# First norm's squares on GpSimd and ScalarE, added on VectorE, and matmuls of constants ahead of the first weights

### What does this kernel compute?

```python
def rmsnorm(x, g):
    xf = x.astype(jnp.float32)
    y = xf * lax.rsqrt(jnp.mean(xf * xf, axis=-1, keepdims=True) + EPS)
    return y.astype(x.dtype) * g

def swiglu(h, w_gu, w_down):
    gu = h @ w_gu
    g, u = gu[..., :D_FF], gu[..., D_FF:]
    return (jax.nn.silu(g) * u) @ w_down

# first_block, opening line of each of its two layers; D_FF = 2816
x = x + 0.5 * swiglu(rmsnorm(x, ffn1_norm[l]), ffn1_w_gu[l], ffn1_w_down[l])
```

### What does the change do?

GpSimd squares x tiles 0 to 3 and ScalarE tiles 4 to 7, each into a buffer of its own (`hid` tiles 16 to 23). VectorE adds them up in `sumsq`: additions 1 and 2 behind the low parts of tiles 2 and 3, additions 3 to 7 behind those of tiles 6 and 7. ScalarE waits for x itself and raises `x_upd`, where GpSimd did. TensorE multiplies the identity 12 times with 256 columns of constants, into a bank that is overwritten later, as soon as the constants are there. GpSimd's additions for the first norm are gone; the other norms are as before.

```diff
--- before.py
+++ after.py
@@ -225,6 +225,7 @@
         sumsq2 = tmp[:, 2, :]
         sumsq, rms_r, up_r = tmp[:, 0, :], tmp[:, 1, :], tmp[:, 2, :]
         squares = [tmp[:, 3 + b, :] for b in range(3)]
+        first_squares = [hid[:, 16 + k, :] for k in range(KD)]
         last_squares = squares + [tmp[:, 2, :]]
         vt = [d2[:, 8 + 3 * b:11 + 3 * b, :].rearrange("p a b -> p (a b)").rearrange(
             "p (t c) -> p t c", t=NT) for b in range(2)]
@@ -573,6 +574,8 @@
             pe.sem_inc(ring_free, 2)
             pe.sem_inc(wdr_free, 2)
             pe.wait_ge(cst_in, 16)
+            for _ in range(12):
+                mm(psum[:, 3, 0:2 * P], ident, cst[:, 0:2 * P], True, True)
             pe.wait_ge(cstb_in, 16)
 
             def row_sums(i, bank):
@@ -1474,14 +1477,18 @@
                     square(m, nxt.i)
 
             for half in range(2):
-                for k in range(4 * half, 4 * half + 2):
-                    high(k, 0, STAGES[0].gain)
-                split_first(0, half, 2 * KD * P)
-                for k in range(4 * half + 2, 4 * half + 4):
-                    high(k, 0, STAGES[0].gain)
+                for c in (2 * half, 2 * half + 1):
+                    act.wait_ge(x_in[c], 16)
+                    act.sem_inc(x_upd, 2)
+                    for k in (2 * c, 2 * c + 1):
+                        high(k, 0, STAGES[0].gain)
+                    if c == 2 * half:
+                        split_first(0, half, 2 * KD * P)
+            act.sem_inc(sq_ready, 4)
+            for k in range(4, KD):
+                act.wait_ge(x_upd, k + 1)
+                nc.scalar.activation(first_squares[k], x[:, k, :], ACT.Square).then_inc(sq_ready, 1)
             act.wait_ge(cst_in, 16)
-            for k in range(KD):
-                square(k, 0)
             act.dma_start(cst[:, C_COS:C_W], t_in["cst"][:, C_COS:C_W]).then_inc(rope_in, 16)
             act.dma_start(g2s[:, :], t_in["g2s"]).then_inc(g2s_in, 16)
             for l in range(LAYERS):
@@ -1947,12 +1954,25 @@
                         low_h(m - 1, nxt.i, nxt.gain)
                 low_h(KD - 1, nxt.i, nxt.gain)
 
+            def add_first_square(k):
+
+                if k < 4:
+                    dve.wait_ge(gstep, k + 1)
+                else:
+                    dve.wait_ge(sq_ready, k + 1)
+                if k > 1:
+                    dve.wait_ge(sq_added, k - 1)
+                nc.vector.tensor_tensor(sumsq, first_squares[0] if k == 1 else sumsq, first_squares[k], ALU.add)\
+                    .then_inc(sq_added, 1)
+
             for half in range(2):
                 for k in range(4 * half, 4 * half + 2):
                     low_h(k, 0, STAGES[0].gain)
                 low_first(0, half, 2 * KD * P)
                 for k in range(4 * half + 2, 4 * half + 4):
                     low_h(k, 0, STAGES[0].gain)
+                for k in ((1, 2), (3, 4, 5, 6, 7))[half]:
+                    add_first_square(k)
             for l in range(LAYERS):
                 n0 = l * LAYER_ITEMS
                 swiglu(2 * l, n0, 3 * l, 4, STAGES[3 * l + 1])
@@ -2447,11 +2467,11 @@
         @block.gpsimd
         def _(pool):
             pool.dma_start(cstb[:, :, :], t_in["cstb"]).then_inc(cstb_in, 16)
-            for c in range(4):
-                pool.wait_ge(x_in[c], 16)
-                pool.sem_inc(x_upd, 2)
+            step = Chain(pool, gstep)
+            for k in range(4):
+                pool.wait_ge(x_in[k // 2], 16)
+                step(nc.gpsimd.tensor_tensor(first_squares[k], x[:, k, :], x[:, k, :], ALU.mult))
             pool.wait_ge(cst_in, 16)
-            step = Chain(pool, gstep)
 
             def add_squares(i, n, tiles=KD):
 
@@ -2508,7 +2528,8 @@
                 pool.sem_inc(pooled, 1)
 
             for l in range(LAYERS):
-                add_squares(3 * l, 3 * l)
+                if l:
+                    add_squares(3 * l, 3 * l)
                 add_squares(3 * l + 1, 3 * l + 1)
                 mixer(l)
                 add_squares(3 * l + 2, 3 * l + 2)
```

### What did one profiled run look like?

How to read it: one execution, slowest core, us unless ns; L and a number is a source line. 1 busy time by engine, 2 the same in 40 slices (tenths; PEclk the granted TensorE clock), 3 DMA queues, 4 the chain that set the end, 5 groups by cost and what they waited for, 6 DMA issues and landing times.

```text
span 3067.4 us, 34784 instructions
## 1 busy us (share of the span) xinstructions
PE 2945.1 (96%) x13736; PEld 2313.9 (75%) x13736; DVE 1525.3 (50%) x2144; ACT 1004.6 (33%) x1495; POOL 235.1 (8%) x208
## 2 busy tenths in 40 slices
PE   7999998999999999999999999998799999999998
PEld 6888775588887888877468888776488666788887
DVE  4344565543345443455654434676445696444344
ACT  4222433432224322242443222542223212332223
POOL 1000021000000000011110000100000542100000
PEclk9999999999999999999999999999599999999999
DMA  3232230022222222232013222222000122222222
GB/s 128 102 102 86 90 109 27 15 98 101 103 85 96 100 85 103 92 110 77 14 45 128 88 103 92 88 70 86 1 1 1 48 66 66 82 100 85 103 92 83
DMA packets 52033, 241.72 MB, mean 79 GB/s; under 512 B 6024, under 2 KB 6344, under 8 KB 31584
## 3 DMA queue, kind: packets, MB, share of 16 engines
q1 hardware_dynamic: 50096, 233.38, 21.9%
q10 hardware_dynamic: 1440, 6.77, 0.6%
q0 software_dynamic: 400, 0.23, 0.0%
HBM read 238.34 MB, written 2.10 MB: 78 GB/s over the span
## 4 chain that ended last, share of the span: by engine, by line
PE 84%; DVE 9%; ACT 3%; issue 1%; POOL 1%; DMA 1%; SPq 0%; POOLq 0%; DVEq 0%; ACTq 0%; PEldq 0%
PE psum L474 83%; DVE ring_lo L1700 1%; DVE stat L1904 1%; PE psum L796 1%; POOL scr L2462 1%; ACT highs L1260 0%; DMA ring<-in_wmix 0%; DVE scr L1912 0%; DVE highs L1700 0%; DVE scr L2261 0%; DVE hid L1893 0%; ACT highs L1327 0%; DMA x<-in_x 0%; DVE scr L1889 0%; DVE scr L1891 0%
## 5 line engine op out<-in xcount | busy, mean ns | idle before, releaser
L474 PE MATMUL psum<-highs 128*128 128x512 f32 (+1 forms) x3776 | 1330.7, 390 | 29.3 <-DVE ring_lo L1700 19.2
L474 PE MATMUL psum<-highs,ring_lo 128*128 128x512 f32 (+1 forms) x2696 | 1032.4, 390 | 0.0
L474 PEld LDWEIGHTS psum<-highs 128*128 128x128 f32 x3776 | 706.7, 188 | 188.5 <-issue 38.8
L474 PE MATMUL psum<-h_lo,highs 128*128 128x512 f32 x1952 | 761.2, 390 | 0.0
L1700 DVE TENSOR_TENSOR ring_lo<-ring,highs 128x2048 fp32r<-128x2048 f32 (+3 forms) x163 | 354.9, 2179 | 779.3 <-ACT highs L1327 704.0
L474 PEld LDWEIGHTS psum<-highs,ring_lo 128*128 128x128 f32 (+1 forms) x2696 | 506.3, 188 | 107.3 <-issue 0.5
L474 PEld LDWEIGHTS psum<-h_lo,highs 128*128 128x128 f32 x1952 | 366.9, 188 | 76.9 <-issue 0.5
L1327 ACT ACTIVATE highs<-ring 128x2048 fp32r<-128x2048 f32 x110 | 206.5, 1877 | 564.7 <-DMA ring<-in_wgu 540.1
L1700 DVE TENSOR_TENSOR highs<-hid,highs 128x512 fp32r<-128x512 f32 x220 | 157.4, 716 | 205.6 <-ACT highs L1354 113.1
L2462 POOL TENSOR_TENSOR scr<-scr 128x512 f32<-128x512 f32 x52 | 82.6, 1588 | 1769.4 <-ACT scr L1285 1767.3
L474 PE MATMUL psum<-highs,wdr_lo 128*128 128x512 f32 x488 | 190.0, 389 | 0.0
(11 more groups left out here) (395 smaller groups left out, 3086.4 us busy)
## 6 DMA issues: line engine op xcount, KB each, us to landing
ring<-in_wgu SPq DMA_DIRECT2D x105, 1024.0 KB, 4.9
wdr<-in_wd SPq DMA_DIRECT2D x110, 256.0 KB, 2.6
ring<-in_wd SPq DMA_DIRECT2D x25, 1024.0 KB, 4.8
ring<-in_wmix SPq DMA_DIRECT2D x22, 1024.0 KB, 5.1
ring<-in_wmix SPq DMA_DIRECT2D x24, 704.0 KB, 4.2
ring<-in_wproj SPq DMA_DIRECT2D x22, 512.0 KB, 3.5
ring<-in_wgu SPq DMA_DIRECT2D x10, 512.0 KB, 5.3
mixw<-in_wsmall ACTq DMA_DIRECT2D x3, 1280.0 KB, 5.7
```

The costliest lines, as they stand in the source:

```text
L474: return nc.tensor.matmul(o, w, r, start=start, stop=stop, skip_group_check=True)
```

### How fast was the old version?

| what | value |
|---|---|
| time, median of 3 runs (lowest to highest) | 3079.05 us (3075.14 to 3080.71) |
| profiled execution, its own time | 3069.2 us |
| profiled execution, span | 3067.4 us |
| TensorE matmuls busy | 2945.1 us, 96% of the span |
| VectorE busy | 1525.3 us, 50% |
| ScalarE busy | 1004.6 us, 33% |
| GpSimd busy | 235.1 us, 8% |
| mean granted TensorE clock | 0.977 |
| chain of waits that ended last | PE 84%, DVE 9%, ACT 3%, POOL 1%, DMA 1% |

### What did the forecast say?

The prediction took TensorE to bound nearly the whole kernel: 5.2 us from an earlier item 1 plus 2.3 us of clock, 7.5 us, less a few tenths for stalls, 7.2 us, giving 3071.9 us, range 3068 to 3076.5.

### Faster or slower?

The edit hardly moved the run time (-0.33%).

| | before | after |
|---|---|---|
| time, median of 8 runs (lowest to highest) | 3075.5 us (3072.88 to 3080.71) | 3066.45 us (3061.97 to 3069.45) |
| ratio, 95% interval | | 0.9967 (0.9956 to 0.9978) |
| span of the profiled execution | 3067.4 us | 3064.6 us |
| row sums start | 29.02 us | 23.18 us |
| item 1 starts on TensorE | 30.75 us | 24.75 us |

The change made the kernel faster by a ratio of 0.9967, which is 10.1 us of 3075.5 (6.8 to 13.5 us); the medians lie 9.05 us apart. The timed runs of the kernel before now number eight, the three first ones among them, and their median is 3075.5 us instead of 3079.05.

What follows compares the result with a forecast made beforehand.

Steps and rivals of the forecast that it cites:

- TensorE bounds the kernel: Whole kernel: TensorE bounds nearly all of it, so time taken from its queue in the first 40 us should reach the end.
- The wait of TensorE goes: Between item 0 and the row sums: TensorE's idle 5.05 us for GpSimd's seven additions is taken away.
- The next limit: Start of item 1: its split, 2.29 us on VectorE behind the additions, limits next and is done at about 25.5 us.
- GpSimd's squares push VectorE back by 2 to 3 us: VectorE's opening work: GpSimd's four squares delay it 2 to 3 us; TensorE still starts item 1 5.2 us earlier.
- The clock is worth 2.3 us behind the wait: Item 1's first 11 matmuls: with hardly an idle time, the half-clock loss of 11 x 0.21 = 2.3 us goes.
- The products of constants gain little: Ahead of item 0: twelve products end near 12.5 us; what item 0 wins by full clock is mostly that delay.
- The sum of 7.2 us: Whole kernel: 5.2 us earlier item 1 plus 2.3 us of clock, less a few tenths, giving 3071.9 us.
- stalls that did not come: Taken off the summed gain of 7.5 us: a few tenths for small stalls, leaving 7.2 us.
- the way to the other side: Constants' products stay at half clock, item 0 is held back 5 us, clock falls before item 1: 3080 us.

### Why was the prediction partly right and missed its range?

The main cause: the seven additions for the first norm no longer run on GpSimd, where TensorE waited 5.05 us for them; with them on VectorE, behind squares that GpSimd and ScalarE make early, item 1, the second of TensorE's weight blocks, starts 6.0 us earlier (24.75 instead of 30.75 us) and at full clock, which gives 2.15 us more in its gate products. The lead is 8.15 us when ScalarE reads the norm's factor (31.46 instead of 39.61 us), and with the additions alone put back on GpSimd only 2.04 us of it were left. So the early squares in buffers of their own and the products of constants give 2.04 us without the move of the additions; what the move would give with the old squares was not run.

- *TensorE bounds the kernel, so that time taken from its queue in the first 40 us reaches the end.* Borne out, within the scatter: 8.07 us of the lead were there at 398 us, and the median lies 8.0 us under that of the kernel before (3066.45 against 3074.44 us of 35 runs). In single profiles later falls of the clock changed the lead: the spans of two pairs differ by 2.8 and 11.5 us.
- *The wait of TensorE goes.* Right. The idle time ahead of the row sums is gone.
- *The next limit is the low part of item 1's weights on VectorE, behind the additions, at about 25.5 us.* Right in kind: TensorE waits 0.62 us for it. It was ready at 24.7 us. TensorE itself is nearly as late: in the second profile of the changed kernel its row sums lasted until item 1 started at 24.91 us, without a wait.
- *GpSimd's squares push VectorE back by 2 to 3 us, so that item 1 starts 5.2 us earlier.* Mis-sized, and with it the largest term of the sum: 1.6 us. Two low parts of x took 2.98 us beside the squares of tiles 2 and 3, instead of 1.41. The squares of tiles 0 and 1 ran from 4.85 to 7.0 us, as soon as x was there, and cost VectorE nothing, as its first work on x began at 6.99. So item 1 gained 6.0 us of start, not 5.2. The Trainium skill says in "SBUF — State Buffer", section "Who interferes with whom", that a VectorE instruction with two SBUF inputs contends with a GpSimd instruction that reads SBUF. The traces agree: with the additions put back on GpSimd they came 2.04 us apart, against 1.43 with VectorE idle, and VectorE's four low parts took 6.39 us instead of 2.8.
- *The clock is worth 2.3 us behind the wait.* Right: 2.15 us in item 1, and 3.06 us together with the row sums, when the kernel before had its wait filled with products of constants and nothing else changed (the factor read at 36.55 instead of 39.61 us). The Trainium skill, "TensorE: Matmul & The Clock Gate", section "HAM oscillation — how this bites in real kernels", describes it so: a wait lets the clock fall, and the work behind the wait starts at half speed. The trace agrees: behind 5.05 us of idle time the first 11 matmuls of item 1 came 0.44 us apart, and 0.23 us apart once the wait was filled.
- *The products of constants gain little.* Right: they ended at 12.4 us (12.5 was forecast), and without them item 1 started 0.24 us later; that kernel took 3067.32 us, the changed one 3066.45, a difference within the scatter. Put alone into the kernel before they changed its time by a ratio of 0.9996 (0.9983 to 1.0008).
- *The sum of 7.2 us, subtracted from 3079.05 us, gives 3071.9, range 3068 to 3076.5.* This is the step that failed, since 3066.45 us lies under the range: both the sum and the time it was subtracted from were mis-sized. The sum was 0.95 us short of the 8.15 us at the start: 0.8 us too little for the start of item 1 (5.2 us forecast, 6.0 measured), 0.15 too much for the clock, and 0.3 taken off for stalls that did not come. The larger part is the base: three runs of the kernel before had a median of 3079.05 us, eight had 3075.5, and 35 later ones 3074.44, which is 4.6 us lower. The forecast missed by 5.45 us, and these two parts come to 5.6. The base alone put right, 3074.44 less 7.2 us, gives 3067.2 us; the sum alone put right, 3079.05 less 8.15 us, gives 3070.9. Two profiles of the kernel before, alike in the first 40 us, have spans of 3067.4 and 3074.7 us. The second is level with the first at 398 us and falls behind it at four falls of the clock that the first has not: it is 1.5 us behind after the fall at 462 us, 3.0 after 1418, 5.0 after 1540 and 6.5 after 1998. The timed runs of this kernel reach from 3068.93 to 3083.29 us. The range, laid around one such base, had no room for that.
- *As the way to the other side: the clock stays at half through the constants' products.* It did not: 24 instructions took 7.27 us, where all of them at half clock would take 10 to 11 (an estimate: twice the pace of 20 such instructions that took 4.48 us at full clock), and item 0 ran at full clock from 12.1 us.

The measured gain, 10.1 us (6.8 to 13.5) by the eight runs on either side, holds the 8.15 us. Against the 35 later runs of the kernel before it is 8.0 us, so the rest is no more than the scatter of the base.

### What carries over to other kernels?

When TensorE waits for a sum that GpSimd makes, try VectorE for it and start its parts as the data lands; here that paid more than warming the clock ahead of the first weights did. Where GpSimd must help, give it work at a time when VectorE is idle: its first two squares cost nothing, its second two cost VectorE 1.6 us, and its additions, the clock that they cost TensorE included, 6.1 us of the start. A change of a few us in a 3 ms kernel is read from the timeline of its own stretch; the time before must come from more than three runs where the clock falls in other places each time.

### What did the runs show of the hardware?

- With the additions put back on GpSimd, an idle time of only 2.06 us ahead of the row sums (eight products with one column each) was followed by item 1 at half clock, 0.44 us from matmul to matmul from 28.04 to 34.15 us. In the changed kernel, with 0.62 us of idle time behind the row sums, the clock stayed.
- GpSimd squares a 128x512 float32 tile (a product, both inputs the same) in 1.08 us (2.15 / 2) while VectorE is idle; an addition of two different tiles took 1.3 us.
- The same program, with the same start, differs by 7.3 us of span in two executions, and 6.5 us of that arose at four falls of the clock, each of 3.4 or 6.8 us, that the other execution has not.
- The same idle time of TensorE at the same place is followed by a fall of the clock in one execution and not in another: behind 1.79 us of idle time in the first mixer the changed kernel's clock fell at 429 us in its first profile and not in its second.
